# Expert stage: a unit's tokens turned beside the activations of the unit two places ahead

### What is the reference?

```python
idx, wts = _route(t, w_router, router_bias)      # two experts of each token

def expert_block(args):
    xb, e = args                                 # the tokens of one block, one expert
    return (jax.nn.silu(xb @ w1[e]) * (xb @ w3[e])) @ w2[e]
...
y_rows = yb.reshape(-1, d)[dest] * wts.reshape(-1)[order][:, None].astype(t.dtype)
return jnp.zeros_like(t).at[tok].add(y_rows)
```

### What does the change do?

Only TensorE's order changes. `tokens_in` of side 0, for the unit two places ahead of the one whose activations are turned, moves from behind `up_and_gate` to directly behind `act_turn`; it now has a wait of its own for the copy of the tokens before (`xs_ready`), which `up_and_gate` had held. On side 1 `act_turn` and `tokens_in` change places. The other engines keep their programs.

```diff
@@ -992,16 +992,18 @@
                 here, then = i * 16 + 16, i * 16 + 16 + 16 * (j == SLOTS - 1)
                 with pe.If(u < n):
                     act_turn(0, u + 1)
+                    with pe.If(u + 1 < n):
+                        pe.wait_ge(xs_ready[0], u + 2)
+                        tokens_in(0, u + 3)
                     if j == 0:
                         with pe.If(i < nh):
 
                             up_and_gate(1, j, i + 1, here)
+                            act_turn(1, i + 1)
                             tokens_in(1, i + 2)
-                            act_turn(1, i + 1)
                     with pe.If(u + 1 < n):
 
                         up_and_gate(0, (j + 1) % SLOTS, u + 2, then)
-                        tokens_in(0, u + 3)
                     if j == 0:
                         with pe.If(i < nh):
                             down(1, j, i + 1, here)
```

### Where does the old version spend its time?

How to read it: one execution, slowest core, us unless ns; L and a number is a source line. 1 busy time by engine, 2 the same in 40 slices (tenths; PEclk the granted TensorE clock), 3 DMA queues, 4 the chain that set the end, 5 groups by cost and what they waited for, 6 DMA issues and landing times.

```text
span 1352.2 us, 15697 instructions
## 1 busy us (share of the span) xinstructions
PE 1195.5 (88%) x5546; PEld 698.6 (52%) x5546; DVE 530.1 (39%) x915; ACT 302.8 (22%) x507; POOL 135.9 (10%) x188
## 2 busy tenths in 40 slices
PE   7799999989999999999899893499999997878854
PEld 1588878864666676666666663233333332222212
DVE  2776466722666686544433326211011110000116
ACT  2633122231334333212222222011111011000002
POOL 0000000000111010201000003112222121111110
PEclk9899799989999999999999996599999999999986
DMA  9134535520111111211212401699999999999942
GB/s 389 72 128 152 193 126 212 187 78 0 48 63 48 47 48 48 77 64 48 78 63 94 148 0 63 271 426 425 422 423 420 427 413 425 428 424 425 427 179 112
DMA packets 40019, 274.50 MB, mean 203 GB/s; under 512 B 7428, under 2 KB 7940, under 8 KB 28064
## 3 DMA queue, kind: packets, MB, share of 16 engines
q1 hardware_dynamic: 34208, 265.41, 48.6%
q0 software_dynamic: 5760, 8.41, 1.7%
HBM read 270.90 MB, written 13.37 MB: 210 GB/s over the span
## 4 chain that ended last, share of the span: by engine, by line
PE 72%; DMA 15%; DVE 8%; ACT 2%; issue 2%; SPq 0%; POOL 0%; DVEq 0%; ACTq 0%; POOLq 0%
PE psum L601 69%; DMA ering<-in_wb 12%; PE psum L825 1%; PE psum L939 1%; DVE amx L1513 1%; DVE sc L1502 1%; DMA gat<-expert_rows 1%; DVE g L1296 1%; DMA ring<-in_stream 1%; DMA xr<-token_rows,idx 1%; DMA ada<-in_adaw 1%; PE psum L959 1%; PE psum L1017 0%; DVE ytmp L1296 0%; ACT E L1029 0%
## 5 line engine op out<-in xcount | busy, mean ns | idle before, releaser
L601 PE MATMUL psum<-ering,xs 128*64 128x512 f32 x1056 | 244.6, 612 | 38.0 <-DMA ering<-in_wa 19.9
L601 PE MATMUL psum<-Hhi,ring_hi 128*128 128x512 f32 x472 | 196.2, 416 | 1.0 <-ACT gth L1029 1.0
L601 PE MATMUL psum<-Hlo,ring_hi 128*128 128x512 f32 x472 | 186.7, 396 | 0.0
L601 PE MATMUL psum<-Hhi,ring_lo 128*128 128x512 f32 x472 | 185.5, 393 | 0.0
L1296 DVE TENSOR_TENSOR sg<-sg,psum 128x256 f32<-128x256 f32 x66 | 27.8, 421 | 380.8 <-ACT sg L1029 379.7
L601 PEld LDWEIGHTS psum<-ering,xs 128*64 128x64 f32 x1056 | 73.3, 140 | 186.6 <-issue 132.3
L601 PE MATMUL psum<-ering,at 128*64 128x512 f32 x528 | 119.5, 597 | 0.8 <-ACT at L1029 0.8
L1296 DVE TENSOR_TENSOR ring_lo<-ring,ring_hi 128x1024 fp32r<-128x1024 f32 x71 | 87.7, 1235 | 54.1 <-ACT ring_hi L1029 52.6
L601 PEld LDWEIGHTS psum<-Hhi,ring_hi 128*128 128x128 f32 x472 | 90.0, 191 | 27.4 <-issue 9.0
L601 PEld LDWEIGHTS psum<-Hlo,ring_hi 128*128 128x128 f32 x472 | 89.9, 190 | 21.8 <-issue 4.3
L601 PEld LDWEIGHTS psum<-Hhi,ring_lo 128*128 128x128 f32 x472 | 89.5, 190 | 20.2
(11 more groups left out here) (300 smaller groups left out, 1523.3 us busy)
## 6 DMA issues: line engine op xcount, KB each, us to landing
ering<-in_wa SPq DMA_DIRECT2D x28, 2048.0 KB, 19.5
ering<-in_wb SPq DMA_DIRECT2D x28, 2048.0 KB, 24.1
ering<-in_w SPq DMA_DIRECT2D x28, 2048.0 KB, 27.5
ring<-in_stream SPq DMA_DIRECT2D x87, 512.0 KB, 4.1
ada_ring<-in_stream SPq DMA_DIRECT2D x32, 512.0 KB, 3.3
ada<-in_adaw SPq DMA_DIRECT2D x4, 2048.0 KB, 17.9
gat<-expert_rows SPq DMA_DIRECT2D x4, 1024.0 KB, 8.2
Hx<-in_xT SPq DMA_DIRECT2D x1, 2048.0 KB, 17.0
```

Source lines behind the costliest of these rows:

```text
L601: return nc.tensor.matmul(out, lhsT, rhs, start=start, stop=stop)
```

### How long did it take before?

| | before |
|---|---|
| median of three runs | 1354.32 us (1353.87 to 1354.68) |
| profiled execution: its time, its span | 1354.09 us, 1352.2 us |
| granted TensorE clock over the span | 0.948 |
| busy: TensorE, VectorE, ScalarE, GpSimd | 88%, 39%, 22%, 10% |
| chain that ended last: TensorE, DMA, VectorE | 72%, 15%, 8% |
| of it the landing of `wb` | 12% |
| issue to landing, median: `wa`, `wb`, `w2` | 19.5, 24.1, 27.5 us, 28 transfers each |
| issue to landing, median: gather, scatter | 8.2 us (37), 8.1 us (33) |

### What was expected?

The prediction took expert-weight transfers, not TensorE, to bound the kernel where the change acts; other TensorE costs and savings ended in weight waits, leaving 0.6 us saved at the last unit: 1354.3 - 0.6 = 1353.7 us, range 1352.0 to 1355.3.

### Did it help?

Run time went up by 0.95%.

The kernel with the change takes 1367.23 us (1366.92 to 1368.18) against 1354.50 us (1353.87 to 1356.15) for the kernel before on the same chip: a ratio of 1.0095, 95% interval 1.0079 to 1.0111. That is 12.7 us slower; the forecast was 1353.7 us.

A forecast was written before the change was run, and what follows sets the result against it.

The forecast's parts named there:

- 37.8 us of waits for weights: TensorE's waits for the two up halves, 880 to 1310 us (19.9 + 17.9 us); TensorE time lost earlier was to end there.
- the transfers of weights bound the stage: From 900 us on the sixteen DMA engines are full, at 424 to 425 GB/s, whether or not TensorE waits.
- spare work in the queue keeps them full: TensorE's order matters only if a buffer comes free so late that weight transfers run dry; they have spare work.
- The rival, a gather that lands late because it is issued behind a scatter: Five rounds: gathers 0.7 us late in two units each, plus 0.6 us, if transfers ran dry: 1364 us; slower 0.11.
- 0.6 us a round lost on side 1: Five rounds with a second unit: its turning no longer fills the 1.34 us activation pause; cost ends in weight waits.
- 0.6 us would be saved at the end: Last unit: 0.66 us of turning no longer stands before the down matmuls, which started 0.58 us later; saves 0.6 us.

### Why was the prediction wrong?

- **Main cause.** With the change TensorE stalls once, for 8.92 us, in the first iteration. It asks for the third unit's tokens right behind the first unit's activations, 1.2 us after the second unit's tokens were turned. With one buffer that second turning is what releases the third gather, and the gather takes 9.0 us from issue to landing. The stall, a slower restart (1.8 us more for the next 32 up matmuls) and the 0.6 us of side 1 make up most of the 11.8 us by which the first down matmuls of side 0, and with them the first refill of weights, come later. Before it comes, the sixteen DMA engines, which bound the stage, run empty (share 0.00 for 6 us). With the early turning in the first iteration alone the kernel took 1362.64 us against 1354.19 us (ratio 1.0060, 95% interval 1.0043 to 1.0078): 8.1 of the 12.7 us.
- **The rest.** With the whole change except in that iteration the kernel took 1359.00 us (ratio 1.0030, 1.0017 to 1.0043), 4.1 us. There the turning waits up to 2.0 us for a gather seven times, some of the matmuls behind such a wait run at a lower granted clock, and in the rounds with a second unit the refill comes so late that the transfers run short. The two parts make 8.1 + 4.1 = 12.2 us.
- **The step that failed.** The forecast put all time that TensorE might lose into its 37.8 us of waits for weights, where it was to end, and had no term for a wait for tokens. Both halves were wrong. The waits for tokens came to 18.9 us, 8.92 us of it at the start. And the 37.8 us were no protection: in the kernel before, the first of them ended at 1118.70 us, 217 us behind the first refill. What protects the transfers is the work still in the queue when the next refill is issued. Its last transfer landed 5.3 us behind the first refill (907.4 and 902.08 us) and 6.3 us behind that of the next round (955.3 and 949.04 us), and not even all of that could be used: the old order with 7 us of repeated matmuls in the second round, and no gather late, lost 4.1 us of them (ratio 1.0030, 1.0018 to 1.0043).
- **That the transfers of weights bound the stage: right.** In all runs the time moved with the stretch from the first to the last weight issue, to within 2.1 us (427.9 us against 414.8 with the change). The Trainium skill, "DMA: Bandwidth & Descriptors", section "Anatomy of one DMA — SWDGE (gpsimd) path", says that DMA engines do not wait on semaphores and that the wait lies on the issuing sequencer ahead of dispatch. The trace agrees: nothing was moved from 907 to 913 us, and SyncE issued the next load at 912.10 us.
- **That spare work in the queue keeps them full: judged from an average.** A DMA share of 1.01 over 50 us said that the queue did not run empty, and not how near it came.
- **The rival, a gather that lands late because it is issued behind a scatter: right mechanism, mis-sized and missing its main term.** It put 0.7 us on two units of each of five rounds, though its own times, a landing at 1022.3 us for a turning at 1022.0 us, give 0.3 us. Measured behind the start were seven waits of 10.0 us in all, six of them of 1.3 to 1.8 us, about one in each round, where the scatters of both sides stand ahead of the gather. At the start no scatter is involved: the next gather waits for the turning just made, and that was not looked at. The chance of a slower kernel, 0.11, rested on this rival; that its 1364 us lies near the measured time is luck.
- **That 0.6 us a round lost on side 1 would be absorbed: right.** The pause that side 1's turning of tokens used to fill measured 1.40 us, where the forecast had 1.34. With side 1's two turnings exchanged and nothing else the kernel took 1351.99 us (ratio 0.9986, 0.9973 to 0.9999).
- **That 0.6 us would be saved at the end: right, and of no weight.** From the end of the last up matmuls to the issue of the final loads it took 1296.89 to 1310.82, 13.9 us before, and 1310.73 to 1324.03, 13.3 us after.
- **The way around.** With three buffers for the gathers and the changed order the kernel took 1355.88 us against 1353.55 us (ratio 1.0021, 1.0005 to 1.0038), and with three buffers and the old order 1354.34 us (0.9999, 0.9984 to 1.0013). Some 10 of the 12.7 us thus went away with earlier gathers, under the same order of TensorE. The changed order was not faster than the old one with one buffer or with three.

### What carries over to other kernels?

- When a ring feeds the engines that bound the stage, look at what is left in the queue at the next refill: landing time of the last transfer minus issue time of the refill, at its smallest over the stage. This is at most what a consumer may be late. Here 7 us of lateness against 6.3 us cost 4.1 us, and about 11 us against 5.3 us cost 8.1 us. Waits of the consumer later on are not that slack.
- When an operation is moved ahead, measure the distance from what releases its input to its new place, in the first iteration by itself: there the code ahead of the loop may have just consumed the buffer. Here 10.2 us passed from the end of one turning (878.2 us) to the start of the next (888.41 us), 9.0 us of them from issue to landing. That much other work has to stand between two turnings, or it takes a second buffer and an early place for the gather in its own engine's order.

### What did the runs show of the hardware?

- A gather of one unit's tokens landed 8.2 us after its issue at the median beside the full weight traffic, and 8.8 us after the change. The Trainium skill, "DMA: Bandwidth & Descriptors", section "Anatomy of one DMA — SWDGE (gpsimd) path", puts the fixed cost of a transfer at about 2 us and adds its bytes over 436 GB/s; for a gather of up to 256 KB (128 rows of 2 KB) that gives at most 2.6 us, an estimate by that page. Beside the 2 MB transfers of this stage the traces have some three times as much.
- The stall had an echo in TensorE's clock. In the 8.40 us without work the granted clock fell, and the work behind it began at 0.50, the lower level of 1.2 GHz; the 32 up matmuls took 8.90 us in place of 7.09. With the early turning left out of the first iteration, a wait of 1.91 us was followed by 32 up matmuls of 8.78 us. The windows after the change:

```profile
877.00:880.00 3.00, 1.68 (x10) 0.62 (x6) 1.44 (x3) 0.77 (x2) 0.84 (x2) 1.00 1.01 431
880.00:888.40 8.40, 0.00 (x0) 0.00 (x0) 0.00 (x0) 0.00 (x0) 0.37 (x1) 0.67 1.01 425
888.40:891.00 2.60, 2.58 (x8) 1.25 (x10) 0.00 (x0) 0.00 (x0) 0.00 (x0) 0.50 1.03 441
891.00:893.00 2.00, 2.00 (x8) 0.54 (x6) 0.00 (x0) 0.00 (x0) 0.00 (x0) 0.50 0.98 418
893.00:895.00 2.00, 2.00 (x12) 0.72 (x10) 0.00 (x0) 0.00 (x0) 0.00 (x0) 0.96 1.02 434
```
